# Plain fp32 own-row products and a new order in turn 0 of a hybrid DeltaNet / S5 block

## What was changed

All products for the core's own rows (S5 output stage, z, gates, `w_proj_a`, `w_out`) become one plain fp32 matmul each, straight from the raw weight tile. Their 50 tiles are no longer split; a load into a raw slot waits for the matmul that read it, where it waited for the split. `hO`, the own rows of `h` in plain fp32, is made once by VectorE. Tiles 7 and 8 of the S5 output stage load in that stage into buffers of their own, not ahead of it. The low parts that are left go to GpSimd, all but one. In turn 0 the order of products is keys, query, z block, values; ScalarE does the decays behind the two evictions of the keys. The splits of a head's first two tiles stand one turn earlier.

```diff
+def tile_of_head(h, s):
+    if h == 0:
+        return TILE_DN + {"k": 0, "q": 1, "v": 2 + OWN_TILES * len(blocks_of_turn(0))}[s]
+    return tile_of_turn(h) + "qkv".index(s)
...
-TILES_S5B = range(TILE_GLU + 1, TILE_DN)
+TILE_LATE = TILE_ZB + RW - 1
+TILES_S5B = range(TILE_LATE + 1, TILE_DN)
...
-LO_ON_DVE = set(range(TILE_GLU + 3, TILE_DN + 2, 2)) | {TILE_GLU} | set(range(TILE_LAST + 4, TILE_OUT, 2)) | set(range(TILE_OUT + 3, NTILES, 2))
+SPLIT = [n for n in range(TILE_U, TILE_ZB)] + sorted(tile_of_head(t, s) for t in range(HEADS) for s in "qkv")
+LO_ON_DVE = {TILE_DN + 1}
...
+        def wait_landed(eng, t):
+            eng.wait_ge(w_landed[t % RL], 16 * (t // RL + 1))
+
+        def wait_read(eng, t):
+
+            if t in SPLIT:
+                wait_lo(eng, t)
+            else:
+                eng.wait_ge(w_used, t + 1)
...
-            if before:
-                wait_lo(sp, max(before))
+            for n in sorted({max([n for n in before if (n in SPLIT) == split], default=-1) for split in (True, False)} - {-1}):
+                wait_read(sp, n)
             sp.dma_start(raw_of(t), a["w"][t]).then_inc(w_landed[t % RL], 16)
...
+                    pe.wait_ge(own_ready, 1)
                     for t in range(TILE_ZB, TILE_GLU):
-                        wait_lo(pe, t)
+                        wait_landed(pe, t)
                         for kk in range(2):
                             k = 2 * (t - TILE_ZB) + kk
-                            mm = product3(pe, ps[:, 0, :], *own_rows(k), wH[:, t % RS, kk * CW:(kk + 1) * CW], wL[:, t % RS, kk * CW:(kk + 1) * CW],
-                                          k == 0, k == KT - 1)
+                            mm = pe.matmul(ps[:, 0, :], hO[:, k, :], raw_of(t)[:, kk * CW:(kk + 1) * CW], start=(k == 0), stop=(k == KT - 1))
...
+                    dve.tensor_tensor(hO[:, :, :], hH[:, :, T - OWN:T].bitcast(F32), hL[:, :, T - OWN:T].bitcast(F32), ALU.add).then_inc(own_ready, 1)
...
                         if t == 0:
-                            units(pe, t, 0, 32)
+                            units(pe, t, 8, 24)
+                            units(pe, t, 0, 8)
+                            units(pe, t, UNITS_HEAD, units_of(t))
                             keys(t)
-                            units(pe, t, 32, 38)
+                            units(pe, t, 24, 32)
                             gram(t)
-                            units(pe, t, 38, units_of(t))
+                            units(pe, t, 32, UNITS_HEAD)
...
                         if t == 0:
-                            split_hi(act, tile + 2)
+                            evict(t, "k", 0)
+                            evict(t, "k", 1)
                             for n in range(NT):
                                 decay_offset(t, n)
                             for g in range(NQ):
                                 decay(t, g)
                             own_decay(t)
                             evict(t, "q", 0)
-                            evict(t, "k", 0)
-                            evict(t, "k", 1)
-                            split_hi(act, tile + 3)
-                            split_hi(act, tile + 4)
                             tanh(t, "k")
+                            split_hi(act, tile_of_head(t, "v"))
+                            for n in blocks_of_turn(t):
+                                own(n)
+                            keys(t)
+                            split_hi(act, tile_of_turn(t + 1))
                             evict(t, "v", 0)
-                            keys(t)
+                            split_hi(act, tile_of_turn(t + 1) + 1)
                             evict(t, "v", 1)
...
                     for n in range(2):
-                        mm = product3(pe, ps[:, 4 + n, :], oT[0][:, LH, :], oT[1][:, LH, :], wH[:, t % RS, half(n)], wL[:, t % RS, half(n)], False, True)
+                        mm = pe.matmul(ps[:, 4 + n, :], o7[:, :], raw_of(t)[:, half(n)], start=False, stop=True)
...
                         for n in range(2):
-                            mm = product3(pe, ps[:, 6 + n, :], mT[0][:, k, :], mT[1][:, k, :], wH[:, t % RS, half(n)], wL[:, t % RS, half(n)],
-                                          k == 0, k == KT - 1)
+                            mm = pe.matmul(ps[:, 6 + n, :], mT[:, k, :], raw_of(t)[:, half(n)], start=(k == 0), stop=(k == KT - 1))
```

More of the change, by code:

```diff
@@ L111, in raw_of @@
             return raw[:, t % RW, :]
+        def wait_landed(eng, t):
+            eng.wait_ge(w_landed[t % RL], 16 * (t // RL + 1))
         def wait_lo(eng, t):
             on_dve = t in LO_ON_DVE
-            eng.wait_ge(w_lo_dve if on_dve else w_lo, len([n for n in range(t + 1) if (n in LO_ON_DVE) == on_dve]))
+            eng.wait_ge(w_lo_dve if on_dve else w_lo, len([n for n in SPLIT if n <= t and (n in LO_ON_DVE) == on_dve]))
+        def wait_read(eng, t):
[3 more added lines that the diff above has]
+                eng.wait_ge(w_used, t + 1)
         def load_w(sp, t):
@@ L442, in _ @@
                         sp.wait_ge(dg_in[n], 16 * STEP * CT // NK)
-                    for t in range(TILE_LATE, TILES_S5B[0]):
-                        load_w(sp, t)
+                    load_w(sp, TILE_LATE)
                     for i in range(CT):
@@ L494, in _ @@
                     s5_magnitudes(act)
-                    for j in range(3, 5):
-                        split_hi(act, j)
+                    split_hi(act, 3)
                     act.wait_ge(ba_in, 48)
@@ L649, in _ @@
                                 mm = product3(pe, ps[:, jr, :], hH[:, k, STEP - 1 - jr::STEP], hL[:, k, STEP - 1 - jr::STEP],
-                                              wH[:, t % RS, kk * CW:(kk + 1) * CW], wL[:, t % RS, kk * CW:(kk + 1) * CW], k == 0, k == KT - 1)
+                                              *(w[:, kk * CW:(kk + 1) * CW] for w in w_parts(t)), k == 0, k == KT - 1)
                         mm.then_inc(w_used, 1)
@@ L1068, in _ @@
                 def _(pool):
-                    for t in range(TILE_ZB + RS, TILE_DN + 2):
-                        if t not in LO_ON_DVE:
-                            split_lo(pool, t)
+                    split_lo(pool, TILE_DN)
                 @block.vector
                 def _(dve):
+                    dve.tensor_tensor(hO[:, :, :], hH[:, :, T - OWN:T].bitcast(F32), hL[:, :, T - OWN:T].bitcast(F32), ALU.add).then_inc(own_ready, 1)
                     dve.wait_ge(gate_in, 48)
@@ L1108, in _ @@
                     dve.scalar_tensor_tensor(gateB[:, :], ps[:, 6:8, :].rearrange("p a b -> p (a b)"), 0.5, gateB[:, :], ALU.mult, ALU.add)
-                    split_lo(dve, TILE_PB + 5)
+                    split_lo(dve, TILE_DN + 1)
         tsb = sb_in(tstack)
         Oall = tsb("Oall", [P, HEADS, HD])
-        nw = tsb("nw", [P, HD])
         sso = tsb("sso", [P, HEADS])
         ro = tsb("ro", [P, HEADS])
-        oT, mT = ([t[:, :, n * P:(n + 1) * P] for t in (hH, hL)] for n in range(2))
         ssq = tsb("ssq", [P, HEADS])
@@ L1156, in build_program @@
             even = flat(mb)[:, NT * 32:NT * 96].rearrange("p (n i) -> p n i", n=NT)
+            oT = rg[1]
+            sqj = mb[:, 6, :]
             attnT = qsq
@@ L1187, in build_program @@
             for t in range(TURNS):
-                fills += [f"q{t}", f"k{t}_0", f"k{t}_1", f"v{t}_0", f"v{t}_1"] if t < HEADS else []
-                fills += [OWN_BLOCKS[n] for n in blocks_of_turn(t)]
+                own = [OWN_BLOCKS[n] for n in blocks_of_turn(t)]
+                fills += [f"k{t}_0", f"k{t}_1", f"q{t}", *own, f"v{t}_0", f"v{t}_1"] if t == 0 else []
+                fills += [f"q{t}", f"k{t}_0", f"k{t}_1", f"v{t}_0", f"v{t}_1"] if 0 < t < HEADS else []
+                fills += own if t >= HEADS else []
             fill_no = {n: i for i, n in enumerate(fills)}
@@ L1252, in head_unit @@
                 dst = acc_bank(name)[:, 0:QW] if s == "q" else acc_bank(name)
-                mm = product3(pe, dst, wH[:, tile % RS, k * P:(k + 1) * P], wL[:, tile % RS, k * P:(k + 1) * P], hH[:, k, sl], hL[:, k, sl],
+                mm = product3(pe, dst, *(w[:, k * P:(k + 1) * P] for w in w_parts(tile)), hH[:, k, sl], hL[:, k, sl],
                               k == 0, k == KT - 1)
@@ L1314, in _ @@
                                 sp.wait_ge(y_lev[g], (NL - 1) * HEADS)
+                        elif t == TILES_LAST[5]:
+                            sp.wait_ge(S["so_done"], HEADS - 1)
                         elif t == TILES_LAST[6]:
@@ L1556, in own @@
                         act.activation(dst, acc_bank(name), ACT.Tanh, scale=0.5).then_inc(acc_free[fill_no[name] % 2], 1)
-                    def own_split(t, u0, u1):
-                        for u in range(u0, u1):
-                            if u % OWN_TILES == 0 and 1 <= u // OWN_TILES <= len(blocks_of_turn(t)):
-                                own(blocks_of_turn(t)[u // OWN_TILES - 1])
-                            split_hi(act, tile_of_turn(t) + u + 2)
```

(58 more changed lines are left out.)

138 lines of the change are left out of this document (47 added, 91 removed).

## The program it belongs to

```python
h = rmsnorm(x) * (1.0 + scale[:, None, :]) + shift[:, None, :]      # x: 1 x 1024 x 1024, fp32
proj = h @ w_in                                                     # 1024 x 7184
qkv, z_a, beta_in, a_in, u_s5, z_b, gate_a, gate_b = split(proj)
# branch A: 8 heads of 128: causal conv + silu on q, k, v, gated delta rule by chunks, gated rmsnorm
o = rmsnorm(gated_delta_rule(q, k, v, g, beta)) * norm_w
y_a = (o * silu(z_a)) @ w_proj_a
# branch B: S5 scan over 1024 rows, then
gy = gelu(y)
y_b = (gy * sigmoid(gy @ glu_w + glu_b) * silu(z_b)) @ w_proj_b
merged = sigmoid(gate_a) * y_a + sigmoid(gate_b) * y_b
x = x + gate[:, None, :] * (merged @ w_out)
out = rmsnorm(x) * final_norm_w
```

## Baseline

| | before |
|---|---|
| median of 3 runs | 762.74 us (760.04 to 766.7) |
| the profiled execution | 764.39 us |
| its span, slowest core (core 6) | 762.6 us |
| span of the other cores | 748.3 to 758.9 us |
| mean granted TensorE clock, cores 0-3 / 4-7 (median) | 0.931 / 0.903 |
| TensorE matmuls busy | 641.4 us (84%) |
| VectorE / ScalarE / GpSimd busy | 511.9 / 315.5 / 270.6 us |
| `wL` on GpSimd (line 136) | 59 times, 144.1 us |
| `wH` on ScalarE (line 132) | 67 times, 70.2 us |

### Its profile

The page is one execution under the profiler, slowest core; times in us unless marked ns, Lnnn a source line. Parts: engine busy times, 40 slices in busy tenths (PEclk is TensorE's granted clock), DMA queues, the critical chain, the costliest instruction groups (busy, mean ns, idle before and its releaser), DMA issues. The chain is left out here.

```text
span 762.6 us, 10134 instructions; the slowest of 8 cores (748.3 to 762.6 us)
## 1 busy us (share of the span) xinstructions
PE 641.4 (84%) x3530; PEld 505.3 (66%) x3530; DVE 511.9 (67%) x1351; ACT 315.5 (41%) x701; POOL 270.6 (35%) x170
## 2 busy tenths in 40 slices
PE   2867997559867897799999999999999998796954
PEld 2433997336654575677777887778778786584743
DVE  2257899897405224667887878878788786767543
ACT  3453703212333254434545345463445544433632
POOL 1054659443214141721303123131322206725643
PEclk9987787758778998999999999999999999878978
DMA  8836100012349131410201102010020102525170
GB/s 261 263 117 221 56 0 1 0 17 39 97 118 352 57 129 51 165 56 29 84 28 41 44 29 84 28 56 29 29 84 1 57 28 83 202 103 183 66 276 28
DMA packets 22755, 68.46 MB, mean 90 GB/s; under 512 B 7344, under 2 KB 8176, under 8 KB 21424
## 3 DMA queue, kind: packets, MB, share of 16 engines
q1 hardware_dynamic: 21040, 63.57, 25.2%
q10 hardware_dynamic: 1664, 4.24, 1.6%
HBM read 65.80 MB, written 0.82 MB: 87 GB/s over the span
## 5 line engine op out<-in xcount | busy, mean ns | idle before, releaser
L136 POOL TENSOR_TENSOR wL<-raw,wH 128x1024 fp32r<-128x1024 f32 x59 | 144.1, 2453 | 192.3 <-ACT wH L132 192.2
L141 PE MATMUL ps<-hH,wH 128*128 128x512 f32 (+1 forms) x320 | 133.7, 418 | 2.8 <-PEq L979 2.3
L143 PE MATMUL ps<-hH,wL 128*128 128x512 f32 (+1 forms) x320 | 119.6, 374 | 0.0
L142 PE MATMUL ps<-hL,wH 128*128 128x512 f32 (+1 forms) x320 | 119.3, 373 | 0.0
L132 ACT ACTIVATE wH<-raw 128x1024 fp32r<-128x1024 f32 x67 | 70.2, 1055 | 55.1 <-PE ps L143 26.9
L141 PE MATMUL ps<-wH,hH 128*128 128x512 f32 x152 | 73.6, 484 | 18.2 <-POOL wL L136 13.5
L141 PEld LDWEIGHTS ps<-hH,wH 128*128 128x128 f32 x320 | 61.7, 193 | 12.2 <-issue 5.4
L143 PEld LDWEIGHTS ps<-hH,wL 128*128 128x128 f32 x320 | 61.4, 192 | 11.1
L142 PE MATMUL ps<-wL,hH 128*128 128x512 f32 x152 | 67.3, 443 | 0.0
L143 PE MATMUL ps<-wH,hL 128*128 128x512 f32 x152 | 66.9, 440 | 0.0
L142 PEld LDWEIGHTS ps<-hL,wH 128*128 128x128 f32 x320 | 61.9, 193 | 4.2
(11 more groups left out here) (396 smaller groups left out, 1350.6 us busy)
## 6 DMA issues: line engine op xcount, KB each, us to landing
raw<-in_w_dram SPq DMA_DIRECT2D x67, 512.0 KB, 3.4
wada<-in_wada_dram SPq DMA_DIRECT2D x8, 1024.0 KB, 7.3
wada<-in_wada_dram SPq DMA_DIRECT2D x2, 2048.0 KB, 17.5
rg<-g_scratch SPq DMA_DIRECT2D x8, 512.0 KB, 3.6
xr<-in_x_dram ACTq DMA_DIRECT2D x5, 512.0 KB, 9.0
xr<-in_x_dram SPq DMA_DIRECT2D x3, 512.0 KB, 7.3
kc<-in_w_dram SPq DMA_DIRECT2D x2, 512.0 KB, 4.7
cst<-in_cst_dram SPq DMA_DIRECT2D x1, 512.0 KB, 9.0
```

Of the source, the lines that this page charges most:

```text
L136: ins = eng.tensor_tensor(wL[:, t % RS, :], raw_of(t), wH[:, t % RS, :].bitcast(F32), ALU.subtract)
L141: pe.matmul(dst, lh, rh, start=first, stop=False)
L142: pe.matmul(dst, lh, rl, start=False, stop=False)
L143: return pe.matmul(dst, ll, rh, start=False, stop=last)
```

## Expected

TensorE was taken as the bound, alone or shared with a chain of short waits. Savings in the S5 output stage (5 us), turn 0 (7), turns 8 and 9 (4 and 1) and tail (6 and 1) gave 24 us: 739 us, range 727 to 751.

## Timing with the edit

Run time went down by 3.0%.

The kernel after the change took 738.38 us (median of 4 runs, 736.3 to 746.92), the one before 762.37 us in the same comparison (760.04 to 766.7). The ratio is 0.970, with a 95% interval of 0.961 to 0.979: about 24 us faster.

What follows compares the result with a forecast made beforehand.

Steps and rivals of the forecast that it cites:

- price of a plain product: Own-row products: plain fp32 0.44 us against 0.69 us split, so each of 100 loses 0.25 us at full clock.
- VectorE running beside an idle GpSimd: Turns 8 and 9: 1 us more saved where DVE (VectorE) runs beside an idle GpSimd.
- S5 output stage: 20 cheaper products save about 7 us, less the gate matmuls' wait for transfers: 5 us net.
- Turn 0: Keys first come some 4 us sooner and the z block fills TensorE's 6.23 us wait: 7 us net saved.
- VectorE's recurrence: Turn 0: the recurrence on VectorE gains only the keys' 4 us, which holds the turn's saving to 7 us net.
- Turns 8 and 9: TensorE is its own bound only in the second stretch, 20.46 of 21 us busy: some 17 products save 4 us, VectorE 1 more.
- Tail: 18 cheaper products, half of them at half clock, save 6 us, and two subtractions of VectorE 1 us.
- The strongest way to the other side: TensorE idles into half clock, plain product 0.87 against 0.69 us, 14 us lost over 80 products: 773 us; slower by over 1%: 0.03.

## Review

### Why the prediction was right in its total and wrong in its steps

The predicted 739 us and the direction came out (738.38 us). The sum behind it did not: the price of a plain product was misread, and three of the four stages came out on other terms than those named. That the total fits is luck.

- **The main cause of the outcome.** In turns 8 and 9 the subtractions that made `wL`, on GpSimd and VectorE, held up VectorE's part of the state chain and of the systems, and through it TensorE. The stretch fell from 87.2 to 72.4 us. Taking these subtractions alone out of the kernel before, with copies and three-matmul products kept, brought it to 67.1 us and the kernel to 744.7 us beside 764.9. The prediction had given 1 us for VectorE running beside an idle GpSimd. Whole windows of this stretch on core 7, before and then without the subtractions, show the two ways in which TensorE lost (bounds and length, busy us and count of TensorE's matmuls and weight loads, VectorE, ScalarE and GpSimd, then granted clock, DMA share, GB/s):

```profile
626.90:713.30 86.40, 72.21 (x382) 57.11 (x380) 54.64 (x140) 40.28 (x67) 53.37 (x26) 0.88 0.42 141
```

```profile
629.70:696.60 66.90, 61.59 (x382) 49.11 (x380) 39.66 (x135) 39.69 (x66) 3.41 (x6) 1.00 0.52 181
```

  TensorE's idle time fell from 14.2 to 5.3 us, and the same 382 matmuls took 10.6 us less at the higher clock. Most of this is the engines' time and not a wait for `wL`: with the subtractions made again on constant operands, and nobody waiting for the results, this stretch took 12.2 us and turn 7 ahead of it 4.6 us more than with no splits at all, 16.8 of the 20.1 us. No run separates VectorE's own subtractions from GpSimd's. In the trace of core 6 before, VectorE's six take 9.7 us (1.2 to 2.35 us each), and beside GpSimd two 128 x 512 operations took 2704 ns each against 683 ns without, three 128 x 1024 steps 1945 against 1282 ns. The Trainium skill, "SBUF — State Buffer", section "SBUF: two separate sides", has a shared port pair between a VectorE instruction with two SBUF inputs and a GpSimd one that reads SBUF, which the one that starts first keeps for its whole length; these slow instructions have two SBUF inputs, GpSimd's subtractions read SBUF, and the trace agrees.

- **The step that failed: the price of a plain product.** The prediction read "9.61 us for 22", the row of the adaLN gate in the S5 output stage, as 22 products and priced one at 0.44 us against 0.69 us for the split one. They were 22 records of 11 products: the gate has 16 products, and its line counts 32 matmuls. A plain fp32 product of 128 x 128 by 512 columns is two records of 0.43 us, 0.86 us at full clock, and so costs 0.17 us more than three fp32r matmuls. Two rows of the kernel after, TensorE's timeline in turn 9, show it: the two records start at 688.09 and the next matmul at 688.95.

```profile
688.09 1.02 PE L1266 MATMUL ps<-vc,rg 128*128 128x512 f32 x2
688.95 0.38 PE L1419 MATMUL ps<-xs,kn 128*128 128x128 f32 x2
```

  With three fp32r matmuls and no splits in turns 8 and 9, the stretch took 66.0 us, 6.4 us less than with plain products. The change pays this and gains in spite of it. In the Trainium skill, "FP8 and Floating Point Precision", section "TensorE Precision Notes", a true FP32 matmul is four passes through the array; 512 columns four times at 2.4 GHz would be 0.85 us, an estimate from that page's four passes, and the trace's 0.86 us agrees.

- **S5 output stage, -5 us predicted, +5.7 us measured.** The prediction took 2 us off its saving for transfers that the gate's matmuls wait for. That wait was real; the saving was not there. TensorE's timeline after has these waits for the gate's weights, none of which stood before (start, length, count, in brackets idle time before):

```profile
236.78 6.23 PE L1014 MATMUL ps<-wada,cB 128*128 128x512 f32 x10 [2.99 <-DMA wada<-in_wada_dram]
...
248.84 7.13 PE L1014 MATMUL ps<-wada,cB 128*128 128x512 f32 x16 [2.81 <-DMA wada<-in_wada_dram]
```

  Behind the first wait, 10 records took 6.23 us, 0.62 us each; behind the second, 0.45 us. With two of the stage's tiles loaded in 32 columns only, the stage took 41.0 instead of 43.8 us. 20 products at 0.17 us more, 3.4 us, are of the size of the 2.9 us that are left; no run isolated them.

- **Turn 0, -7 us predicted, -7.2 us measured.** Right in size and largely in mechanism: the keys come first, and the z block fills TensorE's wait for their convolution. The keys' second half is evicted 11.7 us after the start of the turn (275.89 against 264.23 us) where it had been 16.5 us (280.10 against 263.64 us), 4.8 us sooner where the prediction had some 4. ScalarE and TensorE after:

```profile
275.89 0.68 ACT L1495 ACTIVATE kc<-ps,cw 128x512 f32<-128x512 f32 x1
...
277.82 5.36 PE L1231 MATMUL ps<-raw,hO 128*128 128x512 f32 x12
283.53 1.98 PE L1231 MATMUL ps<-raw,hO 128*128 128x512 f32 x4 [0.35 <-DMA raw<-in_w_dram]
285.35 1.04 PE L1332 MATMUL ps<-cst,kc 128*128 128x128 f32 x8
```

  The transposes of the keys followed with no wait where they had waited 6.23 us. With the old order put back alone, turn 0 took 77.1 us on the cores at a granted clock above 0.9, so the order gives some 5 us; where the other 2 come from is not shown. The prediction held VectorE's recurrence to gain only the keys' 4 us. It was no limit: counted from the start of the turn it began only 0.8 us sooner than before (40.3 for 41.2 us, means over the cores), and turn 1 came forward by all 7 us. With the old order put back it began at 34.3 us, and the turn was longer all the same.

- **Turns 8 and 9, -5 us predicted, -14.8 us measured.** The prediction took TensorE's own work to be the limit only in the last 21 us of these turns, and gave 4 us for some 17 cheaper products there. That was the wrong term. Products cost more there, not less; what went was idle time in front of them and time at a lower clock.

- **Tail, -7 us predicted, -2.5 us measured.** The prediction had 6 us from 18 cheaper products, which were priced too low, and 1 us from two subtractions. After, the last 16 took 14.65 us as 32 records, the first of them at half clock (windows of 0.55, then 1.00); before, they took 15.1 us from 738.66 us on, with 1.3 us of waits for `wL` among them.

- **The strongest way to the other side** had TensorE idle enough to be granted half its clock, plain products at 0.87 us, and 773 us. The price was right for a reason not foreseen, at full clock. The clock went the other way: in turns 8 and 9 of core 7 it rose from windows of 0.77 to 0.94 to windows of 1.00, as TensorE's idle time went. The kernel before without its subtractions in these turns shows the same 1.00 with three matmuls a product, so the clock followed the waits.

The total was met because errors of opposite sign cancelled: the S5 output stage and the tail came out 10.7 and 4.5 us worse than forecast, turns 8 and 9 came out 9.8 us better, and 3.3 us, for which no cause is shown, lay ahead of all of them.

### What to carry to other kernels

Before pricing a matmul from a row, divide its count by the number of calls in the program; here one fp32 call left two records. When helper work runs on engines that also serve a chain, the wait that names the chain's engine is the one to follow back: only 2.6 us of TensorE's waits named the split tile, while these turns took 20 us less once the subtractions were out. To divide a cost between parts, take each out of the kernel that has it: put back into the new kernel, the copies met slots that came free later, and the stretch grew by 25.7 us. And read the stretch ahead as well: with the copies taken out of the old kernel, these turns took 5.6 us less, turn 7 took 5.9 us more, and the kernel's time stayed.

### What the runs showed of the hardware that was not expected

- A small VectorE instruction beside GpSimd's work can take several times its length: on core 6 `ro`, 128 x 7, took 1111 ns before and 167 ns after, and the two `X<-R`, 128 x 512, 2704 ns each and 683 ns. It depends on when the other starts: on cores 3 and 7 only one of the two was slow before (2.86 us).
- The 26 copies of about 1.06 us that ScalarE made in this stretch cost some 1.1 us once the subtractions were gone (67.1 against 66.0 us), though they stand in front of the chain's scalings.
- TensorE's busy time is no measure of the work given to it: 641.4 and 639.3 us, at a lower granted clock with cheaper products and at a higher one with dearer ones.
